# A second value staging buffer, squares added on arrival, later stores of the second tile, and a reordered tail in an eight-core decoder block

## The edit

- A second staging buffer `vst1`, in the memory of `hT[3]`, takes the values of tile 1; the wait of ScalarE for the earlier store begins with tile 2, and the x of tile 3 waits for both stores.
- Squares of tile 1: ScalarE squares two slices after the gate part of tile 0 and the other six after its first value part; VectorE adds two of them after each quarter of x, not all eight at the end.
- On TensorE the value part 0 of tile 0 is split: two banks, then the sum of squares of tile 0, then the other two banks.
- `mTg0` and `mTg1` lie elsewhere and are loaded earlier.
- The four stores of tile 1 (4 MB) leave from the SyncE queue behind the loads of out weights, not from ScalarE's queue amid the out projection of tile 2.
- In the last group the partition sums come after k = 5, not 8; the means after k = 6, not 9; and the scalings ("merged halves") start at k = 8, not 12.

```diff
--- before.py
+++ after.py
@@ -232,6 +232,7 @@
     vst = at(oE, "vst", [128, NH, 4, 128], BF16)
     mst = at(oE, "mst", [128, 4, NH, 128], BF16)
     wsTf = at(oD, "wsTf", [128, NH, 128], F32)
+    vst1 = at(oH[3], "vst1", [128, NH, 4, 128], BF16)
     uT = [at(oF + i * 8 * KB, "uT%d" % i, [128, NH, 512], BF16) for i in range(2)]
     wsT = at(oG, "wsT", [128, NH, 128], BF16)
 
@@ -319,7 +320,7 @@
     sqh = [at(off, "sqh%d" % i, [128, 2, 512], BF16) for i, off in enumerate((sqh0_off, sqh1_off))]
     nh = at(oM[2] + 8 * KB, "nh", [128, 2, 512], BF16)
     mTa = [mTa0, at(oF, "mTa1", [128, NH, 512], BF16), at(oH[3], "mTa2", [128, NH, 512], BF16), mTs]
-    mTg = [at(o, "mTg%d" % i, [128, 4, NH, 128], BF16) for i, o in enumerate((oF + 8 * KB, oG, oH[3] + 8 * KB, oH[1] + 8 * KB))]
+    mTg = [at(o, "mTg%d" % i, [128, 4, NH, 128], BF16) for i, o in enumerate((oH[1] + 8 * KB, oF + 8 * KB, oH[3] + 8 * KB, oH[1] + 8 * KB))]
 
     Ts, Ps, Fr, Ls = (Tq, Tm), (Pb, Pm), (Fq, Fm), (Lc, Lm)
     sq1s, sqs = (sq, sqT[0]), (sqacc, sacc[0])
@@ -334,6 +335,9 @@
 
     def x1_tile(t):
         return X[(0, 1, 2, 0)[t]]
+
+    def v_stage(oi):
+        return vst1 if oi == 1 else vst
 
     def u_buf(t):
         return uT[(t + 1) % 2]
@@ -670,12 +674,13 @@
             load_out(1)
             e.wait_ge(s_mm, use_done("z", 1, 1, 3))
             load_out(2)
+            load_mTg(0)
             e.wait_ge(s_mm, use_done("u", 3, 1, 3))
             load_x(0, 0)
             e.wait_ge(s_gm, 2 * 12)
-            load_mTg(0)
             for i in range(1, 4):
                 load_x(0, i)
+            load_mTg(1)
             for piece in range(3, 6):
                 load_out(piece)
             e.wait_ge(s_mm, len(use_by))
@@ -685,7 +690,6 @@
             load_out(7)
             gmlp_done(e)
             load_mTa(1)
-            load_mTg(1)
             for piece in range(8, 16):
                 load_out(piece)
 
@@ -730,6 +734,9 @@
             for piece in range(o3, o3 + 8):
                 load_out(piece)
             for i in range(4):
+                e.wait_ge(s_fo, 16 + 4 * (i + 1))
+                e.dma_start(out=out_d[1][:, 4 * i:4 * i + 4, :], in_=x1_tile(1)[:, 4 * i:4 * i + 4, :]).then_inc(s_out[1][i], 16)
+            for i in range(4):
                 store_out(2, i)
             for sg in (1, 2):
                 c, d = SEGS[sg][1:]
@@ -770,16 +777,16 @@
                                    start=(c == 0), stop=(c == KC - 1))
                 ins.then_inc(s_mm, 1)
 
-            def first_values(pi):
-
-                for b in range(4):
+            def first_values(pi, bs=(0, 1, 2, 3)):
+
+                for b in bs:
                     bank_free(use_no["v", 0, pi, b])
                 for c in range(KC):
                     if c % 4 == 0:
                         e.wait_ge(s_wv[pi][c // 4], 16)
                     if pi == 2:
                         e.wait_ge(s_hT, c + 1)
-                    for b in range(4):
+                    for b in bs:
                         n = use_no["v", 0, pi, b]
                         ins = e.matmul(ps[use_bank[n]][:, 0:VW[pi]], lhsT=hT[0][:, c, b * 128:(b + 1) * 128], rhs=Wv[pi][:, c, :],
                                        start=(c == 0), stop=(c == KC - 1))
@@ -929,9 +936,12 @@
                             e.matmul(ps[PS_F][:, 0:256], lhsT=ones_f[:], rhs=LFf, start=True, stop=True).then_inc(s_cum, 1)
                 elif oi == 0:
                     for pi in part_pieces[kind]:
-                        first_values(pi)
-                        if pi == 2:
+                        if pi == 0:
+                            first_values(pi, (0, 1))
                             x_sum(0)
+                            first_values(pi, (2, 3))
+                        else:
+                            first_values(pi)
                 else:
                     if kind != "w":
                         e.wait_ge(s_hT, 16 * (oi + 1))
@@ -1123,7 +1133,7 @@
                         for sg in range(3):
                             for k in range(16):
                                 last_second(k, sg)
-                                if sg >= 1 and k == 8:
+                                if sg >= 1 and k == 5:
                                     norm_sum(5 + sg)
                     else:
                         for k in range(16):
@@ -1176,6 +1186,7 @@
                 heads = 3 if pi < 2 else 2
                 e.wait_ge(s_mm, n + 1)
                 src = ps[use_bank[n]][:, 0:heads * 128].rearrange("p (h d) -> p h d", d=128)
+                vst = v_stage(oi)
                 if oi < NCH:
                     e.wait_ge(s_xr, oi + 1)
                     e.activation(out=vst[:, 3 * pi:3 * pi + heads, b, :], in_=src, func=AF.Copy, scale=rxc[oi % 2][:, b:b + 1]).then_inc(s_evA, 1)
@@ -1185,7 +1196,7 @@
             def store_v(oi):
                 e.wait_ge(s_evA, use_cnt[use_no["v", oi, 1, 3]])
                 tt = ORDER[oi]
-                e.dma_start(out=Vs[tt % NCH, tt // NCH], in_=vst[:].rearrange("p h b d -> p (h b d)")).then_inc(s_vst, 16)
+                e.dma_start(out=Vs[tt % NCH, tt // NCH], in_=v_stage(oi)[:].rearrange("p h b d -> p (h b d)")).then_inc(s_vst, 16)
 
             def gm_square(g):
                 if g >= 2:
@@ -1216,7 +1227,7 @@
             for kind, oi in kv_parts:
                 tt = ORDER[oi]
                 nxt = oi + 1 < NT
-                if kind in "vf" and oi >= 1:
+                if kind in "vf" and oi >= 2:
                     e.wait_ge(s_vst, 16 * oi)
                 if kind == "k":
                     if oi == NT - 1:
@@ -1243,8 +1254,8 @@
                             if kind == "v" and oi >= 2 and 2 <= k < 10:
                                 x_square(oi + 1, k - 2)
                             k += 1
-                        if oi == 0 and pi < 2:
-                            for pr in range(4 * pi, 4 * pi + 4):
+                        if oi == 0 and pi != 1:
+                            for pr in ((0, 1) if pi == 2 else range(2, 8)):
                                 x_square(1, pr)
                     if kind != "f":
                         store_v(oi)
@@ -1406,8 +1417,6 @@
                             store_out(0, k - 4)
                         if k == 6:
                             norm_rsqrt(3)
-                        if 8 <= k < 12:
-                            store_out(1, k - 8)
                     for k in range(16):
                         e.wait_ge(s_opa, 48 + k + 1)
                         norm_square(5, k, 3)
@@ -1441,7 +1450,7 @@
                 for k in range(16):
                     e.wait_ge(s_f2e, n_f2(NP - 1, NFG - 1, k, sg))
                     norm_square(6 + sg, k, 2 + (sg > 0))
-                    if sg >= 1 and k == 11:
+                    if sg >= 1 and k == 6:
                         norm_rsqrt(5 + sg)
             norm_rsqrt(8)
 
@@ -1476,6 +1485,8 @@
                 e.tensor_scalar(out=Rx[oi % 2][:], in0=ps[PS_ST][:], scalar1=1.0 / DM, scalar2=EPS, op0=ALU.mult, op1=ALU.add).then_inc(s_xm, 1)
 
             def x_raw(oi, c0, c1):
+                if oi == 3 and c0 == 0:
+                    e.wait_ge(s_vst, 32)
                 for c in range(c0, c1):
                     if c % 4 == 0:
                         e.wait_ge(s_x[c // 4], 16 * (oi + 1))
@@ -1678,8 +1689,8 @@
                     if oi == 0:
                         for i in range(4):
                             x_raw(1, 4 * i, 4 * i + 4)
-                        for pr in range(8):
-                            x_add(1, pr)
+                            x_add(1, 2 * i)
+                            x_add(1, 2 * i + 1)
                         x_split(1)
                         x_mean(1)
                     elif oi == 1:
@@ -1903,14 +1914,14 @@
                         for sg in range(3):
                             for k in range(16):
                                 last_done(k, sg)
-                                if sg >= 1 and k == 9:
+                                if sg >= 1 and k == 6:
                                     norm_mean(5 + sg)
-                                if sg == 1 and k >= 12:
-                                    last_final(0, k - 12)
-                                if sg == 2 and k < 12:
-                                    last_final(0, k + 4)
-                                if sg == 2 and k >= 12:
-                                    last_final(1, k - 12)
+                                if sg == 1 and k >= 8:
+                                    last_final(0, k - 8)
+                                if sg == 2 and k < 8:
+                                    last_final(0, k + 8)
+                                if sg == 2 and k >= 8:
+                                    last_final(1, k - 8)
                     else:
                         for k in range(16):
                             un = 32 * fg + 16 + k
@@ -1927,7 +1938,7 @@
                                 if un == M_TAIL + 7:
```

(2 more changed lines are left out.)

## The program it belongs to

```python
x: (4, 4096, 2048) float32; 8 attention heads and 8 gMLP heads of 128; D_FF = 8192
h = rmsnorm(x, norm_mix_g)
z = h @ w_in                        # q, k, v (1024 each), 8 gate logits, zu, zv (1024 each)
log_f = log_sigmoid(z_f + b_f)
attn = forgetting_attention(q, k, v, log_f)          # causal, F = cumsum(log_f) added to the logits
gm = gelu(zu) * (tril(w_s) @ layernorm(gelu(zv)) + b_s)   # in chunks of 128 tokens
merged = concat(rmsnorm(attn, g_a), rmsnorm(gm, g_g))
x = x + merged @ w_out
h2 = rmsnorm(x, norm_ffn_g)
x = x + relu(h2 @ w_ff1) ** 2 @ w_ff2
return rmsnorm(x, norm_final_g)
```

## The kernel as it stood

| what | value |
|---|---|
| time, median of 3 | 3232.25 us |
| time of the profiled execution | 3232.21 us |
| its span, slowest core (6) | 3230.6 us |
| spans of the eight cores | 3212.7 to 3230.6 us |
| busy: TensorE / VectorE / ScalarE / GpSimd | 96% / 46% / 29% / 29% |
| TensorE busy in 0 to 100 us, granted clock, DMA share | 52.94 us, 0.86, 0.89 |
| TensorE busy in 955 to 1131 us, granted clock, DMA share | 157.38 us, 0.97, 0.57 |
| TensorE busy in 2195 to 2325 us, granted clock, DMA share | 111.58 us, 0.93, 0.61 |
| TensorE busy in 3148 to 3231 us, granted clock, DMA share | 59.54 us, 0.90, 0.37 |

### Its profile

How to read it: one execution, slowest core, us unless ns; L and a number is a source line. 1 busy time by engine, 2 the same in 40 slices (tenths; PEclk the granted TensorE clock), 3 DMA queues, 4 the chain that set the end, 5 groups by cost and what they waited for, 6 DMA issues and landing times.

```text
span 3230.6 us, 47494 instructions; the slowest of 8 cores (3212.7 to 3230.6 us)
## 1 busy us (share of the span) xinstructions
PE 3105.3 (96%) x15407; PEld 1486.3 (46%) x15407; DVE 1477.9 (46%) x2468; ACT 934.6 (29%) x1511; POOL 948.2 (29%) x960
## 2 busy tenths in 40 slices
PE   5899999899999999999999999997999999999997
PEld 3455555444444444444444444443444444444444
DVE  4232423663666356656665565536332232233226
ACT  3122212564443244343434434121101000100113
POOL 1144220210001455565665566243200000000006
PEclk8999999999999999999999999999999999999999
DMA  9486627553106554454444544547444444444343
GB/s 198 122 177 131 153 61 126 122 143 89 53 34 231 145 109 97 101 108 103 108 103 95 104 103 85 120 122 262 130 77 73 74 77 79 79 78 75 73 88 118
DMA packets 104383, 357.64 MB, mean 111 GB/s; under 512 B 9680, under 2 KB 61008, under 8 KB 72784
## 3 DMA queue, kind: packets, MB, share of 16 engines
q0 software_dynamic: 22992, 163.62, 28.9%
q1 hardware_dynamic: 74240, 161.61, 16.6%
q10 hardware_dynamic: 6912, 29.36, 2.6%
HBM read 474.06 MB, written 52.49 MB: 163 GB/s over the span
## 4 chain that ended last, share of the span: by engine, by line
PE 88%; DMA 6%; DVE 2%; issue 2%; ACT 1%; POOL 1%; SPq 0%; ACTq 0%; DVEq 0%; POOLq 0%
PE ps L1083 27%; PE ps L1101 26%; PE ps L797 11%; PE ps L769 6%; PE ps L861 3%; PE ps L806 3%; PE ps L849 3%; PE ps L972 3%; PE ps L975 3%; DMA xq<-x_ext 2%; DMA wring<-w_out_b 1%; DMA Vs<-vst 1%; PE ps L1118 1%; PE ps L869 1%; DMA KV<-Vs 1%
## 5 line engine op out<-in xcount | busy, mean ns | idle before, releaser
L1083 PE MATMUL ps<-h2T,wring 128*128 128x512 bf16 x4096 | 926.7, 380 | 1.2 <-DVE X L1771 1.2
L1101 PE MATMUL ps<-aT,wringb 128*128 128x512 bf16 x3840 | 866.9, 379 | 0.0
L1083 PEld LDWEIGHTS ps<-h2T,wring 128*128 128x128 bf16 x4096 | 400.7, 98 | 477.0 <-issue 4.7
L1101 PEld LDWEIGHTS ps<-aT,wringb 128*128 128x128 bf16 x3840 | 375.0, 98 | 444.1 <-issue 0.4
L2031 POOL TENSOR_TENSOR accm<-accm,Pm 128x512 f32<-128x512 f32 (+3 forms) x416 | 435.4, 1047 | 208.6 <-ACT Pm L1268 184.9
L797 PE MATMUL ps<-hT,W 128*128 128x512 bf16 x2048 | 481.3, 381 | 0.0
L1867 DVE TENSOR_TENSOR X<-X,ps 128x512 f32<-128x512 f32 x480 | 323.0, 685 | 295.7 <-PE ps L1101 295.7
L1268 ACT ACTIVATE Pm<-Tm,NEGF 128x512 bf16<-128x512 f32 x448 | 302.7, 676 | 494.3 <-DVE Tm L1569 268.4
L1569 DVE SCALAR_TENSOR_TENSOR Tm<-ps,Fm 128x512 f32<-128x512 f32 x448 | 283.3, 633 | 295.1 <-PE ps L849 262.6
L1395 ACT ACTIVATE aT<-ps 128x512 bf16<-128x512 f32 x256 | 152.2, 595 | 853.3 <-DVE ps L1862 852.9
L1862 DVE SCALAR_TENSOR_TENSOR ps<-ps,R 128x512 f32<-128x512 f32 x256 | 178.8, 698 | 443.3 <-PE ps L1083 442.2
(11 more groups left out here) (186 smaller groups left out, 2304.1 us busy)
## 6 DMA issues: line engine op xcount, KB each, us to landing
wring<-w_ff POOLq DMA_DIRECT2D x64, 1024.0 KB, 8.4
wringb<-w_ff POOLq DMA_DIRECT2D x63, 1024.0 KB, 8.4
wring<-w_out_b SPq DMA_DIRECT2D x32, 1024.0 KB, 5.8
xq<-x_ext SPq DMA_DIRECT2D x16, 1024.0 KB, 14.5
xq<-x_own SPq DMA_DIRECT2D x16, 1024.0 KB, 10.1
X<-x_own SPq DMA_DIRECT2D x16, 1024.0 KB, 15.9
KVm<-KTs SPq DMA_DIRECT2D x56, 256.0 KB, 4.1
KVm<-Vs SPq DMA_DIRECT2D x56, 256.0 KB, 4.9
```

Source lines behind the costliest of these rows:

```text
L1083: ins = e.matmul(ps[PS_FF[m_f1(p, fg, n) % 3]][:], lhsT=wring[piece % 3][:, c, j * 128:(j + 1) * 128], rhs=h2T[hf][:, c, :], start=(c == 0 ...
L1101: ins = e.matmul(ps[PS_FF[m % 3]][:], lhsT=wring2[piece % 3][:, c, j * 128:(j + 1) * 128], rhs=aT[:, hf, c, :], start=(c == 0), stop=(c == 7))
```

## Forecast, written ahead of the run

TensorE, 96% busy, was taken to set the time, so only its idle holes pay. Terms 21 + 4 + 13 + 3 = 41 us off 3232.25 gave 3191 us; predicted 3192 us, range 3183 to 3205.

## Timing with the edit

Run time went down by 0.73%.

| what | before | after |
|---|---|---|
| time, median | 3232.25 us | 3207.96 us |
| ratio of times, 95% interval | | 0.9927 (0.9912 to 0.9941) |
| time of the profiled execution | 3232.21 us | 3207.07 us |
| its span, slowest core | 3230.6 us (core 6) | 3205.5 us (core 2) |
| spans of the eight cores | 3212.7 to 3230.6 us | 3190.5 to 3205.5 us |

24.3 us came off, where 40 were forecast. The time lies above the range of 3183 to 3205 us.

What follows compares the result with a forecast made beforehand.

Steps and rivals of the forecast that it cites:

- the four places: Where time comes off: front 21 us, out projection of the first pair 4, of the second pair 13, tail 3.
- Front: Second tile's value pass, up to the keys: runs from about 64 us to about 94, 21 us off.
- the new order inside the first tile: Inside tile 0, in the front: gains nothing of its own, since x of tile 1 sets the stretch's end.
- the strongest way to end slower: Values ahead of first tile's sum, stores meeting feed-forward weights: front gains nothing, 15 us lost in each place, about 3245 us.
- The mechanism of the front: Second tile's value pass: own buffer and squares added as x arrives let it run at 28.00 us.
- First out projection: Out projection, first pair: TensorE's 4.8 us wait for mTg goes with the earlier load, counted as 4 us.
- Second out projection: Out projection, second pair: 14.5 us wait for out weights shrinks as second tile's stores leave last, 13 us off.
- Tail: Before the last mean: eight merged scalings left, not twelve, and VectorE lags less ahead of them, 3 us off.

## Afterwards

### Why the prediction was wrong

The direction and the four places were right; the size was not. 41 us were summed, 24.3 came.

- **Front, 21 us counted, 8.7 gained: the main cause.** The step that failed: the prediction put the new order inside the first tile at nothing in its sum, because the x of the second tile sets the end of that stretch. The order was not worth nothing, it cost 9.8 us. The x landed at 61.3 us on core 2, and the values of the second tile started only at 75.4. Two banks of values were put on TensorE ahead of the sum of squares of the first tile. Their weights were still landing, the last quarter at 49 us, so the sum ran at 51.7 instead of 34.9 us on core 2, and with it the scale and the emptying of all banks. In the mean of the cores the values of the second tile started at 74.7 us instead of 64.3. With the sum alone put back to its old place and all else of the change kept, they started at 65.8 and the keys at 94.5 us instead of 104.3: these are the 9.8 us, of the 12.3 that were missing. 8.9 of them stand at the start of that pass and the rest inside it, where its first 64 matmuls ran at a mean granted clock of 0.81 instead of 1.00 (core 2). The prediction named this very hold-up as the strongest way to end slower, and left it out of the sum. The trace of the kernel before had the warning: the last quarter of these weights landed at 49.6 us there too (core 2), 15 us after the sum of squares had run.
- **The mechanism of the front was right.** The second staging buffer and the early squares took the pass of the second tile from 48.1 us (64.3 to 112.4) to 29.6 (74.7 to 104.3), and to 28.7 with the sum put back, where 28.0 were assumed. With the sum put back and the second buffer taken away, the keys began 13.3 us later, with TensorE idle for 10.5 us on core 2; so the buffer carries most of it and the early squares about 5. The key weights were there, as assumed: with the sum put back their first half had landed by 82.0 us on every core, and the keys began at 93.5 or later.
- **The front was also sized on one core.** The 114.78 us of the slowest core stood for all; the mean was 112.4. Even with the sum put back the keys gained 17.9 us, not 21.
- **First out projection, 4 us counted, 3.8 gained.** TensorE's wait for mTg, 3.8 us in the mean of the cores, is gone. No run undoes this part alone, and the stretch is some 790 us long: TensorE's idle time in it fell by 2.7 us in all, as other waits grew by about 1. That the two numbers agree so closely is in part luck.
- **Second out projection, 13 us counted, 9.4 gained.** The stores of the second tile were the cause as argued: with them alone put back on ScalarE's queue the stretch took 8.8 us longer and the wait for out weights was 12.7 to 17.2 us over the cores, as before. What fell short has two parts. The stores then met the first feed-forward weights: held back further, they gave 2.5 us, which the prediction had only in its way to end slower. And 4.3 us of waiting were left (core 2) because the piece of out weights is issued in SyncE's order behind loads of x that wait for stores of the first tile; with that piece issued earlier the stretch shrank by 2.7 us and VectorE became the limit. The two edits were not run together. The Trainium skill, "DMA: Bandwidth & Descriptors", section "Issuing engines are not separate DMA queues", states that DMAs from different engines run on the same 16 DMA engines and interleave. The traces agree: a 1 MB load issued by SyncE took 19.6 to 28.0 us over the cores before, 12.6 to 17.4 after, and 20.4 to 27.2 with the stores alone back on ScalarE's queue.
- **Tail, 3 us counted, 2.7 gained**, from the last group's second half to the end. Both reasons given hold: four scalings fewer behind the last addition took off 1.1 us, and the last addition itself came 1.7 us earlier. No run takes the two apart.
- **Given back:** 1.4 us between the first feed-forward and the second out projection, which no term of the sum had. TensorE's waits for feed-forward weights there are 0.9 us longer (1.8 against 0.9, mean of the cores). Why, no run shows.
- **The forecast of the way to end slower does not add up.** With the front at nothing, 15 us lost in two places and the other three gains kept, its terms give 3242 us, not 3245.

Step by step, in means of the cores: 8.7 + 3.8 - 1.4 + 9.4 - 0.3 + 2.7 = 22.9 us, beside 24.3 by the medians.

### What to carry to other kernels

Work moved into an idle slot of an in-order engine costs whatever it itself waits for, for everything behind it: before filling the slot, look when the operands of the moved work land, not only whether the banks are free. Here a 4 to 6 us hole ahead of a critical sum was filled with work whose weights landed 14 us later. A transfer that is taken out of one congested stretch can land in another (here the stores met the feed-forward weights, for 2.5 us), and in an issuing queue that waits in order, a load stands behind every wait written ahead of it (here the piece of out weights left at 2222.65 us, and at 2214.62 when written ahead of three such waits); look at both. And where cores differ by 18 us, size a term by the mean over the cores, not by the slowest one.

### What was not expected of the hardware

- A 1 MB store from the staging buffer took 21.7 us to land early in the kernel and 3.9 us once the loads around it had landed (before, core 6); with the sum first and one buffer it was 21.3 and 4.6 us (core 2).
- Untouched stretches differ between cores and between runs by several us: the start of the second out projection in the changed kernel lies between 2155.7 and 2171.4 us over the cores, and its mean moved by 3.8 us to another run. The whole time could not tell parts of 3 us apart; the landmarks could.
- The same 64 matmuls of the gate part of the second tile took 8.82 us in the changed kernel and 7.36 us with the sum first, both on core 2. The mean granted clock in the two stretches was 0.81 and 1.00. The slower ones came right behind 18 us in which TensorE had been busy throughout.
- Late weights and a low clock look alike in a long row. Before, the 64 matmuls of value part 0 of the first tile took 13.47 us on core 2, and the next 64 of the same shape 10.85. No wait for weights stands in the first row: the mean granted clock was 0.78 there and 1.00 in the second.
